# Two convolution tiles loaded one stage earlier and centred between ScalarE's first copies

## The diff under test

Tiles 3 and 4 are loaded in the attention stage, behind tiles 0 to 2, on one semaphore that the stage's own queue waits for at its end. `mix_and_norm` loads neither, and the tables `dft_units` follow one another. ScalarE centres tile 3 between its first and its second copy and tile 4 after the second; two squares instead of nine run ahead of `copy_late(0)`, and the other seven behind it. Tile 5 is loaded and centred as before.

```diff
     # attention, sync engine
             for j in range(3):
                 sp.dma_start(m.z[j], m.zhy_dram[j * P:(j + 1) * P, :]).then_inc(s[f"z_loaded{j}"], 16)
             sp.dma_start(m.sub_gain[:, :], m.d["diff_subln_col"][l]).then_inc(s["z_loaded2"], 16)
+            for j in (3, 4):
+                sp.dma_start(m.z[j], m.zhy_dram[j * P:(j + 1) * P, :]).then_inc(s["z_loaded3"], 16)
             sp.wait_ge(s["spectra_loaded"], 32)
             sp.wait_ge(s["z_loaded2"], 32)
+            sp.wait_ge(s["z_loaded3"], 32)
...
     # mix_and_norm, sync engine
-            def load_z(j):
-                sp.dma_start(m.z[j], m.zhy_dram[j * P:(j + 1) * P, :]).then_inc(s[f"z{j}"], 16)
-
             for p in (2, 3, 0, 1):
                 sp.dma_start(m.funit[p], m.d["dft_units"][p]).then_inc(s[f"unit{p}"], 16)
-                if p == 3:
-                    load_z(3)
-                    load_z(4)
...
             sp.wait_ge(s["tapped"], 2)
-            load_z(5)
+            sp.dma_start(m.z[5], m.zhy_dram[5 * P:6 * P, :]).then_inc(s["z5"], 16)
...
     # mix_and_norm, scalar engine
             def centre(j):
 
-                if j >= 3:
-                    act.wait_ge(s[f"z{j}"], 16)
+                if j == 5:
+                    act.wait_ge(s["z5"], 16)
...
             centre(2)
             take_in(0)
+            centre(3)
             take_in(1)
-            squares(0, 9)
-            centre(3)
             centre(4)
+            squares(0, 2)
             copy_late(0)
-            squares(9, 27)
+            squares(2, 27)
             copy_late(1)
             squares(27, 36)
             centre(5)
```

More of the change, by code:

```diff
@@ L785, in attention @@
     SHORT_AT = {4: (0, 0), 8: (0, 1), 12: (0, 2), 16: (1, 0), 20: (1, 1), 24: (1, 2)}
-    with stage(nc, m, "spectra_loaded", "z_loaded0", "z_loaded1", "z_loaded2", "centred", "tapped", "scores0", "scores1", "scores2", "step", "peak", "probs0", "probs1", "probs2", "ratio", "combined",
+    with stage(nc, m, "spectra_loaded", "z_loaded0", "z_loaded1", "z_loaded2", "z_loaded3", "centred", "tapped", "scores0", "scores1", "scores2", "step", "peak", "probs0", "probs1", "probs2", "ratio", "combined",
                "turned", "taken", "valued", "row_out") as (block, s):
@@ L1494, in mix_and_norm @@
     shift, scale = 3 * KD, 4 * KD
-    with stage(nc, m, *(f"unit{p}" for p in range(4)), *(f"inv{p}" for p in range(4)), *(f"z{j}" for j in range(3, 6)),
+    with stage(nc, m, *(f"unit{p}" for p in range(4)), *(f"inv{p}" for p in range(4)), "z5",
                "ctx_loaded", "square", "row_step", "root", "row_scale", "rows_ready", "att_turned", "att_taken", "centre",
```

## What the kernel has to compute

```python
def _hyena_mixer(zh, filt_f, skip, conv_w, conv_b):
    L = zh.shape[1]
    pad = HY_SHORT // 2
    zp = jnp.pad(zh, ((0, 0), (pad, pad), (0, 0)))
    zc = conv_b.astype(F32)
    for j in range(HY_SHORT):                       # HY_SHORT = 3
        zc = zc + zp[:, j:j + L] * conv_w[j].astype(F32)
    v, x1, x2 = jnp.split(zc, HY_ORDER + 1, axis=-1)
    z = x1 * _long_conv(v, filt_f[:, 0], skip[0].astype(F32))
    return x2 * _long_conv(z, filt_f[:, 1], skip[1].astype(F32))

# and, of the attention's rows (128 per head), ahead of the mixing by w_out:
o_da = _rmsnorm(o_da, p['diff_subln_g']) * (1.0 - lam_init)
mix = jnp.concatenate([o_hg, o_da, o_hy], axis=-1) @ p['w_out'].astype(F32)
```

## The kernel as it stood

| what | value |
| --- | --- |
| median of three runs | 4112.74 us |
| the profiled execution's own time | 4117.9 us |
| span of the profile | 4116.0 us |
| mean granted TensorE clock | 0.956 |
| TensorE matmul busy | 3789.2 us (92%) |
| VectorE busy | 1613.1 us (39%) |
| ScalarE busy | 1146.8 us (28%) |
| GpSimd busy | 178.1 us (4%) |
| DMA, mean over the span | 158 GB/s |

### Its profile

How to read it: one execution, slowest core, us unless ns; L and a number is a source line. 1 busy time by engine, 2 the same in 40 slices (tenths; PEclk the granted TensorE clock), 3 DMA queues, 4 the chain that set the end, 5 groups by cost and what they waited for, 6 DMA issues and landing times. The chain is left out here.

```text
span 4116.0 us, 55500 instructions
## 1 busy us (share of the span) xinstructions
PE 3789.2 (92%) x23454; PEld 3037.8 (74%) x23454; DVE 1613.1 (39%) x2864; ACT 1146.8 (28%) x2920; POOL 178.1 (4%) x110
## 2 busy tenths in 40 slices
PE   8899998997959999999889999989889599999996
PEld 3466875666429999999735778656664399999995
DVE  4238723878351111111152487248783511111112
ACT  3452212874111111111144322138721111111112
POOL 0000001000000000000000000110000000000000
PEclk9899999998979999999999999999999699999998
DMA  7411021003346787777482110210122477877774
GB/s 276 150 48 50 30 81 71 1 1 115 111 168 230 280 279 272 267 271 271 174 300 95 49 43 30 88 61 1 53 81 104 159 266 275 280 280 270 274 280 173
DMA packets 319422, 648.97 MB, mean 158 GB/s; under 512 B 19838, under 2 KB 57342, under 8 KB 318408
## 3 DMA queue, kind: packets, MB, share of 16 engines
q1 hardware_dynamic: 305640, 596.14, 40.0%
q0 software_dynamic: 9216, 33.56, 3.5%
q10 hardware_dynamic: 4320, 15.73, 1.0%
HBM read 581.41 MB, written 63.98 MB: 157 GB/s over the span
## 5 line engine op out<-in xcount | busy, mean ns | idle before, releaser
L2156 PE MATMUL ps<-arena 128*128 128x144 f32 x8192 | 1016.3, 287 | 6.7 <-DVE arena L2333 6.7
L2156 PEld LDWEIGHTS ps<-arena 128*128 128x128 f32 x8192 | 1009.4, 191 | 14.6 <-DVE arena L2333 14.6
L291 PE MATMUL ps<-arena 128*128 128x384 f32 x1920 | 628.6, 488 | 2.5 <-PEq L89 2.5
L291 PEld LDWEIGHTS ps<-arena 128*128 128x128 f32 x1920 | 364.0, 191 | 250.5 <-issue 6.4
L2180 PE MATMUL ps<-arena 128*128 128x144 f32 x4096 | 507.1, 286 | 0.0
L2180 PEld LDWEIGHTS ps<-arena 128*128 128x128 f32 x4096 | 503.6, 190 | 0.0
L2344 DVE TENSOR_TENSOR arena<-arena,ps 128x144 f32<-128x144 f32 x256 | 77.9, 304 | 921.5 <-ACT arena L2247 921.5
L2247 ACT ACTIVATE arena<-ps 128x144 f32<-128x144 f32 x256 | 74.3, 290 | 987.9 <-PE ps L2156 987.9
L433 ACT ACTIVATE arena<-ps 128x384 f32<-128x384 f32 (+1 forms) x192 | 86.1, 448 | 692.5 <-PE ps L291 461.5
L2333 DVE TENSOR_SCALAR arena<-ps,mod 128x128 f32<-128x128 f32 x248 | 84.6, 403 | 448.6 <-PE ps L2134 448.6
L288 PE MATMUL ps<-arena 128*128 128x256 f32 x1152 | 257.3, 381 | 0.0
(11 more groups left out here) (327 smaller groups left out, 3509.9 us busy)
## 6 DMA issues: line engine op xcount, KB each, us to landing
arena<-in_w_gate SPq DMA_DIRECT2D x64, 2048.0 KB, 8.0
arena<-in_w_up SPq DMA_DIRECT2D x64, 2048.0 KB, 14.1
arena<-in_w_down SPq DMA_DIRECT2D x64, 2048.0 KB, 12.4
arena<-in_w_mod SPq DMA_DIRECT2D x24, 2048.0 KB, 15.2
arena<-in_w_in SPq DMA_DIRECT2D x28, 1024.0 KB, 5.2
arena<-in_dft_units SPq DMA_DIRECT2D x26, 512.0 KB, 10.2
arena<-x_rows SPq DMA_DIRECT2D x23, 512.0 KB, 6.1
x_rows<-arena ACTq DMA_DIRECT2D x18, 512.0 KB, 2.6
```

Of the source, the lines that this page charges most:

```text
L291: last = nc.tensor.matmul(m.ps[:, at:at + TC], m.Wr[:, slot % 2, k, jj * P:(jj + 1) * P], m.hT[:, k, q * TC:(q + 1) * TC], start=(k == 0), ...
L2156: last = nc.tensor.matmul(m.ps[:, at:at + CAP], m.wbuf[:, 2 * h + which, k, q * P:(q + 1) * P], m.xe[:, e % 2, k, :], start=(k == 0), stop ...
```

## Timing with the edit

The edit hardly moved the run time (-0.17%).

The kernel after takes 4106.94 us (median of 15 runs, 4102.17 to 4110.21). The kernel before, over 15 runs in all, takes 4116.18 us (4109.65 to 4117.33), so the three runs told of at the start were on its fast side. The ratio of the two kernels' runs is 0.9983, with a 95% interval of 0.9976 to 0.9990: 7.0 us of 4116.18 (0.0017 x 4116.18), between 4.1 and 9.9. The two medians taken alone lie 9.24 us apart, inside that interval, so the gain is 7 to 9 us and not known more closely than that. One of the 27 later runs of the kernel before took 8498.33 us and one of the 11 with nine squares (the third experiment) 9310.38 us, about twice the others; the ratios leave these two out.

The account below looks back on a forecast made before the run. VectorE was taken to set the pace at the mixing stage's start, with TensorE binding as closely after the change. Earlier splits of 3.8 and 3.6 us, 7.4 in all, off 4112.74 gave 4105.3 us, range 4102.6 to 4108.3.

Parts of the forecast that it names:

- The transfers queue behind one another: Start of mixing stage: transform tables queue behind two tiles (1.18 MB); moving these away should end TensorE's 1.53 us wait.
- the two sums: First split of each layer: 943.45 to about 939.6, 3.8 us earlier; 2984.57 to 2981.0, 3.6 us earlier.
- the sum: First layer's split: VectorE free at about 939.4 after 6.08 us of taps, TensorE's second 32 matmuls ending at 939.5.
- TensorE's first 64 forward matmuls: Start of mixing stage: first 32 matmuls take 3.81 us, second 32 take 3.66, with tables in time.
- The second layer's sum: Second layer's first split: the same sum from 2973.34 gives 2981.0 against 2984.57, 3.6 us earlier.
- The shift does carry through: Mixing stage after the first split: VectorE runs nearly without a gap, so the split's shift should last to the stage's end.
- The rival forecast: Later mixing stage: weight or row loads absorb the earlier split, added loads cost issue, about 4113.5 us; no separate chance given.
- The squares pushed back: ScalarE in the mixing stage: they have slack, and the second copy, about 1.5 us later, isn't needed before 939.5.
- the loads cost attention: Attention stage: the two added loads lie under hundreds of microseconds of other work.
- both waits: Start of mixing stage: VectorE idle 4.40 us (second layer 4.56) until tile 3 is centred; TensorE waits 1.53 us for tables.
- within 0.2%: Whole kernel: time changes by no more than 0.2%, chance 0.62; faster by over 0.2% had 0.35, slower 0.03.
- The base: Whole kernel: the time before the change, 4112.74 us, from which the 7.4 us were taken.

Follow-up runs that it names:

- the third experiment: Kernel after, with nine squares instead of two ahead of the copy of late phases, behind both centrings: 4107.12 us, ratio to the kernel before 0.9981.

## Review

### Why the prediction was right about the gain and where it missed

**The main cause.** VectorE sets the pace at the start of the mixing stage, and it stood idle 4.40 and 4.56 us there, once in each layer, until ScalarE had centred tile 3 behind nine squares of the attention's rows. With tile 3 centred right after the first copy that wait is 0.18 us in both layers, and VectorE's first split, its first work on the results of the forward transforms, starts 4.16 and 3.38 us earlier in the stage. What follows in the stage waits for that split. Together this is 7.5 us; the measured ratio of 0.9983 (0.9976 to 0.9990) is 7.0 us (4.1 to 9.9), and the medians alone lie 9.2 us apart.

**Both halves of the change are needed.** With the two loads moved to attention and ScalarE's order left as it was, TensorE's wait for its tables was gone, but VectorE still waited 4.73 us and the ratio was 1.0001 (0.9992 to 1.001). With ScalarE's order changed and the loads left in the stage, the centring waited 3.02 us for its tile, TensorE up to 2.91 us for its tables, and the ratio was 0.9994 (0.9985 to 1.0003); the split came only 1.1 us earlier in the first layer and not at all in the second, where TensorE, behind its wait for the tables, ran at half the clock and took what VectorE had gained. At the split the halves give 0 and about 1 us, together 7.5. The new order alone exchanges the wait for the squares for a wait for the tile's transfer, which ends only 1.1 and 1.2 us earlier in the stage; the loads alone shorten no wait that VectorE has.

**The transfers queue behind one another**, as was forecast from the 1.53 us that TensorE waited: the tables wait while the two tiles are ahead of them, and that wait is gone where the tiles are gone. By the Trainium skill, page "DMA: Bandwidth & Descriptors", section "Queues, rings and completion order", each DMA engine consumes a ring's descriptors in ring order. By that rule a tile issued ahead of a table delays it; the trace agrees, with 1.53 us before and none after, and with 1.70 us where the order alone was changed and the tiles stayed in the stage.

**Sizes of the two sums.** The forecast was 3.8 us in the first layer and 3.6 in the second. Measured are 4.16 and 3.38. It named TensorE as what would end last, in the first layer by 0.1 us. In the first layer VectorE's taps ended last: it was free 11.11 us into the stage, against 11.2 in the sum (939.4 less 928.18), but TensorE had begun its forward matmuls 3.68 us into the stage instead of 3.89, and was done before. In the second TensorE did end last, and 1.02 us after VectorE was free, because the clock granted to it was half at the start of the forward matmuls. The term that was mis-sized there is TensorE's first 64 forward matmuls: put at 7.47 us (3.81 and 3.66), they took 8.21 to the split; their start was 3.94 us into the stage instead of 4.30, which gave half of it back. The second layer's sum is also written 0.2 us too high: 2973.34 + 7.47 is 2980.8, not 2981.0. So 7.4 for the 7.5 us measured at the split is in part luck, as errors of up to 0.7 us in its terms went both ways.

**The shift does carry through.** The forecast that nothing later in the stage absorbs it held: the first matmul of the mixing (by `w_out`) starts 5.51 and 3.35 us earlier in the stage. The rival forecast, that the shift would be absorbed and the time stay at about 4113.5 us, did not come about. The extra 1.3 us in the first layer are no work of the change, but go with TensorE's clock, as the last section shows. The squares pushed back behind the centrings cost nothing that shows: from the first split to the mixing the stage took 89.5 and 87.9 us before and 88.2 and 87.9 after, and with seven more squares ahead of ScalarE's copy of the late phases the ratio was still 0.9981 (0.9972 to 0.9990). Nor did the loads cost attention anything: from its first score matmul to the mixing stage it took 231.4 and 231.3 us before, and 230.2 and 229.0 after. Over all five traces it was 231.3 to 231.4 us in the four cases without the added loads and 228.3 to 231.4 in the six with them. Whether the loads shorten it a little is open; the ratio of 1.0001 (0.9992 to 1.001) with the loads alone shows no gain.

**What missed.** The step that failed is the last one, from the sum to the forecast of what the kernel would do. A gain of 7.4 us had been worked out with both waits named, and then "within 0.2%" was given the largest chance, 0.62, because the sum of 4105.3 us ended 0.8 us short of the 0.2% mark at 4104.5; read plainly, that says no change. What the runs showed in its place is a shift clear of noise, a ratio of 0.9983 whose interval, 0.10% to 0.24% off, does not reach 1 and lies on both sides of the mark. A distance of 0.8 us could not decide anything: the three runs that gave the base differed by 3.8 us among themselves.

The base is the term that was mis-sized most: 4112.74 us was the median of three runs, and over 15 it is 4116.18, 3.4 us more. Counted from medians the gain is 9.2 us (0.22%), 1.8 more than the 7.4 of the sum; by the ratio it is 7.0 (0.17%), 0.4 less. That the predicted 4105.3 us lies only 1.6 us below the measured 4106.94 is therefore partly luck, as a base 3.4 us too low and a gain 1.8 us too small by the medians make up for each other.

**How much of the two traces' difference is the change's.** The two spans differ by 13.7 us, twice the gain. 8.86 us lie between the start of the mixing stage and its first matmul of the mixing, over two layers, and 7.5 of these are there at the split already. 2.4 us lie ahead of the first mixing stage, and 2.5 net behind the two stretches (3.6 less 1.1), while the mean granted clock was 0.956 in one profile and 0.959 in the other. 1.2 of the 2.4 us and 2.3 of the 3.6 are the attention stages told of above. A difference of two profiles is no measure of a change this small; the start of one stage to one point in it is a better one, though the clock moves even that by up to 1.7 us.

### What to carry to other kernels

When an engine's list holds work for the critical engine and work that nobody waits for yet, put the first ahead, and look at what the moved instruction then waits for: here the earlier centring without the earlier load brought the split forward by 1.1 us in one layer and not in the other, and the load without the centring by nothing in sum. Sum every engine that the next step waits for, since a wait of 4.4 us can hide another that ends within a microsecond of it, as TensorE's wait for its tables did here. A base from three runs that differ by 3.8 us can't place a forecast 0.8 us to one side of a mark. For a gain of a few microseconds in thousands, measure from the stage's own start in the trace, and forecast the direction apart from the size.

### What the runs showed of the hardware

TensorE's granted clock falls to half for short stretches inside the stage, and they lie elsewhere in each profile. The inverse matmuls of the first layer show what one costs. Windows of the kernel before, of these matmuls alone (columns: stretch in us, its length, busy time and count of PE and of PEld, granted clock, DMA share, GB/s):

```profile
1016.50:1020.30 3.80, 3.80 (x10) 3.06 (x11) 0.55 0.83 261
1020.30:1032.20 11.90, 11.90 (x56) 10.18 (x54) 1.00 0.75 251
```

and of the kernel after:

```profile
1010.30:1024.30 14.00, 14.00 (x64) 12.04 (x64) 1.00 0.78 254
```

The same 64 matmuls take 15.77 us in the timeline of before and 14.08 in that of after. That 1.7 us is more than the extra 1.3 us which the first layer's stage gained behind the split. The slow case isn't found in the kernel before alone. It is also in the second layer with the loads alone moved, and in the second layer of the kernel after with nine squares put ahead of the copy of late phases (timelines of before, after, and these two):

```profile
1016.48 15.77 PE L1603 MATMUL ps<-arena 128*128 128x256 f32 x64 [0.51 <-ACT arena L1798]
1010.26 14.08 PE L1600 MATMUL ps<-arena 128*128 128x256 f32 x64 [0.51 <-ACT arena L1795]
3049.43 15.77 PE L1600 MATMUL ps<-arena 128*128 128x256 f32 x64 [0.51 <-ACT arena L1795]
3046.40 15.77 PE L1600 MATMUL ps<-arena 128*128 128x256 f32 x64 [0.51 <-ACT arena L1795]
```

The windows of the last two, these matmuls alone, have the granted clock of before at their start:

```profile
3049.50:3053.30 3.80, 3.80 (x10) 3.06 (x11) 0.55 0.79 267
3046.40:3050.20 3.80, 3.80 (x10) 3.03 (x11) 0.55 0.67 252
```

In these three of the ten stages that were traced (two layers, five kernels) the stretch from the first split to the first matmul of the mixing takes 89.5 us; in the other seven it takes 87.5 to 88.4. With 1.7 us taken off each of the three, the times from the stage's start to the mixing, both layers added, are 7.2 us less than before for the kernel after, as for the one with nine squares, 0.7 less with ScalarE's order alone and 0.3 more with the loads alone, close to what each gives at the split (7.5, 7.2 and 0.9 less, and 0.1 more). The forward matmuls of the second layer of the kernel after are slower in the same way at their start:

```profile
2961.50:2963.20 1.70, 1.69 (x8) 1.70 (x9) 0.51 1.03 417
2963.20:2970.00 6.80, 6.80 (x63) 6.80 (x63) 1.00 1.03 408
```

Eight matmuls in 1.70 us are 0.21 us each, 63 in 6.80 are 0.108; so 1.70 us at the lower level did the work of 0.86 at the higher, and most of the 1.02 us that VectorE waited for them there is this. By the Trainium skill, page "TensorE: Matmul & The Clock Gate", section "What's actually happening", the gate has two states, 1.2 and 2.4 GHz. The 0.51 and 1.00 of these rows agree. Which stretches fall to the lower level differs between profiles of kernels whose TensorE lists are the same, and no run here forced it; that it made the 1.3 us is read from the windows and timelines and was not tested by itself.
